# An encoder's attention: sums transposed whole by TensorE, halves added by VectorE, outputs scaled by GpSimd

## The chip, the cores and the metric

The kernel runs on one NeuronCore of a Trainium2 chip. The metric is the device time of one execution in microseconds (us), from launch to end. All arithmetic is in float32; where more than one pass is made, a value is split into a high part (rounded to the fast matmul type fp32r) and the rest.

## The reference

A two-layer encoder over 1024 tokens of width 1024. Each layer normalises x, projects it, and runs 16 heads of width 64 of three kinds: six dense heads (kind A, latent queries and keys with a rotary part), six dilated sliding-window heads (kind B), four neighbourhood heads on a 16 x 64 grid with a bias table (kind C). Their outputs are normalised by kind, multiplied by w_out and added to x; then comes an MLP with a squared ReLU.

```python
def dense_attention(q, k, v):          # kind A
    sc = einsum('bqhd,bkhd->bhqk', q_blk, k) * scale
    p = softmax(sc, axis=-1)
    return einsum('bhqk,bkhd->bqhd', p, v)
# kind C: the same on a window of 16 x 32 keys for each patch of queries, plus a bias
mixed = concat([rms_norm(o_a, g_a), rms_norm(o_b, g_b), rms_norm(o_c, g_c)])
x = x + mixed @ w_out[l]
x = x + square(relu(rms_norm(x, g_mlp[l]) @ w_mlp_in[l])) @ w_mlp_out[l]
```

What is changed lies at the end of the attention of a head: the sum of probabilities times values, its turn back to one query per partition, and the division by the softmax denominator.

## The kernel before

Each engine runs its own instruction list, and semaphores tie them together. In the attention stage of a layer the work is cut into **items**: 128 queries of one head against its keys (1024 keys for A and B, 384 for C). There are 16 heads of 8 items, 128 items in all, and four items make a **block** (NB = 32 blocks). The heads come in the order A C A C A C A C A A B B B B B B, so blocks 0 to 19 are of kinds A and C, blocks 20 to 31 of kind B. All engines walk the same steps `for i in range(STEPS)`.

TensorE does in step i: the scores of item i (L1391, L1400); the transposes of the probabilities of item i-2 (L1414, eight of 128 x 128 for A and B, three for C) into banks 4 and 5; the merge of a block, if one is due (L1456, block b at step 4b+11); and a quarter of the weighing of a block (steps 4b+6 to 4b+9; L1446 for A and B, L1439 for C). A weighing sums, for 512 queries, values times probabilities in bank 6 + b % 2. Its stationary operand holds the high part of the values in columns 0 to 63 and the rest in columns 64 to 127, so the bank holds two halves, one above the other in partitions, which are yet to be added. ScalarE copies the bank to SBUF (`copy_sum`, L827, tile oT). The merge turns it back: four products with oT's 128 x 128 pieces as stationary operand and `pair` as moving one (two identity matrices of 64, one under the other), which transposes and adds the halves at once, giving 4 x 64 columns in the same bank. VectorE then multiplies by the reciprocal of the denominators in `output(b)` (L1113 reciprocal, drain, L1115 product, 256 elements a partition) into the output tile O (kinds A, B) or a staging tile oC (kind C), at its step 4b+12, and counts o_ready. The weighing of block b (part 0) waits for o_ready of block b-2, whose bank it takes.

VectorE also takes the maximum of each item's scores (L1124; L1137 and L1129 with bias or mask), and subtracts the high part of each transposed probability group (L950). ScalarE does the exponentials (L845) and the high parts (L838).

GpSimd's queue serves the C heads. `load_grid_values(l, n)` fetches the values of C head n, gathered by patch, in 16 transfers of 64 KB (L613) into the head buffer that this head's weighing reads; TensorE waits for all 16 (grid_v_in) at part 0 of the head's first block. For all but the first C head it is released by pv_done of the second block of C head n-2, whose values lie in the same place. Next in the queue stand `park_grid(l, n-2)`, eight stores of the finished outputs oC to DRAM (L623), which wait for o_ready, and `read_grid(l, n-2)`, one transfer that brings them back in token order into O (L631), which waits for the stores to land. GpSimd issues no arithmetic in this stage. SyncE's queue loads the features, values and bias of the coming heads (L458 to L475, L444), each released by a count of TensorE's or VectorE's.

Of the kernel before, what the change touches and what calls it, by code (L numbers as in the profile page):

```python
# [5 lines left out]
P = 128  # L6
# [4 lines left out]
HD = 64  # L11
# [76 lines left out]
NB = NI // 4  # L88
GRID_BEFORE = [sum(kind_ == "C" for kind_, _, _ in ITEMS[:n_]) for n_ in range(NI)]
STEPS = NI + 12  # L90
TURN_STEP = [n_ + 2 for n_ in range(NI)]
# [124 lines left out]
def encoder(nc, x_in, wstream, gains, lat_gains, cos_in, sin_in, bias_b, bias_c, ident_in, pair_in, out):  # L216
# [34 lines left out]
    ident = sb("ident", [P, P], f32, "ID")  # L251
# [36 lines left out]
    with ctx:  # L288
# [32 lines left out]
        t_done, t_hi, t_lo = sem("t_done"), sem("t_hi"), sem("t_lo")  # L321
        pv_done, ot_ready, mg_done, o_ready = sem("pv_done"), sem("ot_ready"), sem("mg_done"), sem("o_ready")
# [45 lines left out]
        def merged(b):  # L368

            return ps[:, 4 if b == NB - 1 else 6 + b % 2, 0:4 * HD]  # L370
# [228 lines left out]
        def _(pool):  # L599
# [34 lines left out]
            for l in range(DEPTH):  # L634
# [16 lines left out]
                for n in grids:  # L651
                    load_grid_values(l, n)
                    if n > grids[0]:
                        park_grid(l, n - 2)
                        read_grid(l, n - 2)
                park_grid(l, grids[-1])
                read_grid(l, grids[-1])
# [284 lines left out]
        def _(dve):  # L942
# [74 lines left out]
            for l in range(DEPTH):  # L1017
# [81 lines left out]
                def output(b):  # L1099
# [8 lines left out]
                    if kind == "C":  # L1108
                        o = oC[h % 2][:, q:q + 4, :]
                        done = l * HC + h - HA - HB - 1  # L1110
                        if done > 0:
                            dve.wait_ge(grid_parked, done * 8 * 16)
                    dve.reciprocal(a_rd[:, 4 * b:4 * b + 4], a_den[:, 4 * b:4 * b + 4])  # L1113
                    dve.drain()
                    dve.tensor_tensor(o, merged(b).rearrange("p (t d) -> p t d", d=HD),  # L1115
                                      a_rd[:, 4 * b:4 * b + 4].unsqueeze(2).to_broadcast([P, 4, HD]),
                                      ALU.mult).then_inc(o_ready, 1)
# [149 lines left out]
        def _(pe):  # L1267
# [60 lines left out]
            for l in range(DEPTH):  # L1328
# [89 lines left out]
                def weigh(b, part):  # L1418
# [4 lines left out]
                    if part == 0:  # L1423
                        pe.wait_ge(t_lo, l * NGR + ITEM_GROUPS[4 * b + 3][-1] + 1)
                        n, k = b // 2, b // 2 % 2
                        if kind == "C":
                            pe.wait_ge(grid_v_in, (l * HC + h - HA - HB + 1) * 16 * 16)
                        else:
                            done = sum(kd != "C" for kd, _ in HEADS[k:n + 1:2])
                            pe.wait_ge(value_in[k], (l * VALUE_N[k] + done) * 16)  # L1430
                        if b >= 2:
                            pe.wait_ge(o_ready, l * NB + b - 1)
                            pe.wait_ge(ot_ready, l * NB + b - 1)
# [18 lines left out]
                def merge(b):  # L1452
                    pe.wait_ge(ot_ready, l * NB + b + 1)
                    for k in range(4):
                        c = k * P + (b % 2) * 512
                        last = pe.matmul(merged(b)[:, k * HD:(k + 1) * HD], oT[l % 2][:, c:c + P], pair[:, :],  # L1456
                                         start=True, stop=True)
# [211 lines left out]
```

## Time and profile before

| | us |
|---|---|
| median of 3 runs | 2886.41 (2886.2 to 2886.49) |
| the profiled execution | 2887.97 |
| its span, first to last instruction | 2885.9 |

| engine | busy us | share |
|---|---|---|
| TensorE, matmuls | 2826.7 | 98% |
| VectorE | 1703.3 | 59% |
| ScalarE | 1031.5 | 36% |
| GpSimd | 141.3 | 5% |

The page gives for each engine the time in which an instruction of it ran, then a coarse picture of the span in 40 slices, the DMA queues, the chain of work that ended last, and the costliest groups of instructions by source line. The mean granted clock of TensorE over the span is 0.995 of full speed. The attention stages of the two layers lie at about 283 to 635 us and 1713 to 2065 us. A float32 product that is not a transpose shows two matmul records, a transpose one. A GpSimd or SyncE row on a DMA line is the time for issuing; the transfer lands later.

### The profile page before, as it was taken

How to read it: one execution, taken by the hardware profiler on the slowest of the kernel's cores; microseconds unless marked ns; L12 is line 12 of the kernel's file. 1: busy time of each engine (PE TensorE's matmuls, PEld its weight loads, DVE VectorE, ACT ScalarE, POOL GpSimd, SP SyncE). 2: the span in 40 equal slices, each digit the busy share in tenths (PEclk: the TensorE clock that was granted, in tenths of full speed). 3: DMA queues.
4: the chain of work that ended last, by engine and by line, in shares of the span. 5: the costliest groups of instructions: out<-in, count | busy, mean ns of one | idle time of the engine just before them, and what ended most of it. 6: DMA issues, size and time to landing. Idle time of an engine off the chain costs nothing.

```text
span 2885.9 us, 39374 instructions
## 1 busy us (share of the span) xinstructions
PE 2826.7 (98%) x14512; PEld 2419.5 (84%) x14512; DVE 1703.3 (59%) x2948; ACT 1031.5 (36%) x1894; POOL 141.3 (5%) x253
## 2 busy tenths in 40 slices
PE   8999999999999999999999999999999999999998
PEld 7998888878888888888798988888788888888886
DVE  6642878885555455455666337788755455455455
ACT  5332777773211111111244237778732111111112
POOL 0000230000000000000000012300000000000000
PEclk9999999999999999999999999999999999999999
DMA  5656874322111111111146577743221111111111
GB/s 198 197 180 209 183 188 105 92 71 88 33 56 44 44 58 44 44 52 57 46 179 192 177 217 175 177 103 88 74 73 44 44 58 44 44 53 49 44 51 59
DMA packets 150323, 283.59 MB, mean 98 GB/s; under 512 B 15024, under 2 KB 104752, under 8 KB 140464
## 3 DMA queue, kind: packets, MB, share of 16 engines
q1 hardware_dynamic: 139568, 252.45, 29.3%
q0 software_dynamic: 10624, 29.41, 3.6%
q8 instruction: 80, 1.31, 0.2%
q14 instruction: 51, 0.42, 0.0%
HBM read 208.90 MB, written 72.88 MB: 98 GB/s over the span
## 4 chain that ended last, share of the span: by engine, by line
PE 88%; DVE 4%; issue 3%; ACT 2%; DVEq 1%; DMA 1%; SPq 0%; ACTq 0%
PE ps L1505 24%; PE ps L1320 21%; PE ps L1520 18%; PE ps L1400 8%; PE ps L1414 6%; PE ps L1446 5%; PE ps L1456 2%; PE ps L1280 1%; PE ps L1439 1%; PE ps L1362 1%; DVE x L1232 1%; DMA feats<-tst 1%; DVE vbuf L1219 1%; ACT rbuf L888 1%; PE ps L1391 1%
## 5 line engine op out<-in xcount | busy, mean ns | idle before, releaser
L1520 PE MATMUL ps<-w_dn,hid 128*128 128x512 f32 x3072 | 711.6, 391 | 1.4
L1505 PE MATMUL ps<-hT,w_up 128*128 128x512 f32 x3072 | 702.5, 390 | 3.3 <-DVE hT L950 3.3
L1520 PEld LDWEIGHTS ps<-w_dn,hid 128*128 128x128 f32 x3072 | 574.2, 188 | 131.9 <-DVE x L1232 14.1
L1505 PEld LDWEIGHTS ps<-hT,w_up 128*128 128x128 f32 x3072 | 576.4, 188 | 122.8 <-ACT rbuf L888 3.7
L1320 PE MATMUL ps<-ws,hT 128*128 128x384 f32 (+3 forms) x2688 | 518.9, 352 | 6.4 <-DVE hT L950 5.3
L1320 PEld LDWEIGHTS ps<-ws,hT 128*128 128x128 f32 x2688 | 466.3, 191 | 38.1 <-DVE hT L950 5.7
L1232 DVE TENSOR_TENSOR x<-ps,x 128x512 f32<-128x512 f32 x512 | 342.8, 689 | 225.5 <-PE ps L1520 224.7
L1219 DVE TENSOR_TENSOR vbuf<-rbuf 128x512 f32<-128x512 f32 x128 | 88.6, 692 | 370.9 <-ACT rbuf L888 370.9
L838 ACT ACTIVATE pT<-ps 128x512 fp32r<-128x512 f32 (+1 forms) x448 | 240.3, 582 | 138.5 <-PE ps L1414 136.3
L950 DVE TENSOR_TENSOR pT<-ps,pT 128x512 fp32r<-128x512 f32 (+1 forms) x448 | 281.4, 664 | 6.7 <-ACT pT L838 5.8
L888 ACT ACTIVATE rbuf<-ps 128x512 f32<-128x512 f32 x128 | 76.6, 598 | 553.9 <-PE ps L1505 553.9
L845 ACT ACTIVATE prob<-ps,a_nm 128x1024 f32<-128x1024 f32 (+1 forms) x256 | 252.6, 987 | 30.7 <-DVE a_nm L1141 12.5
L874 ACT ACTIVATE w_dn<-raw 128x2048 fp32r<-128x2048 f32 x32 | 61.3, 1917 | 555.8 <-PE ps L1520 555.8
L1414 PE MATMUL ps<-ident,prob 128*128 128x128 f32 x1728 | 232.1, 273 | 0.8
L1414 PEld LDWEIGHTS ps<-ident,prob 128*128 128x128 f32 x1728 | 202.0, 140 | 34.3 <-issue 3.4
L1400 PE MATMUL ps<-head 128*128 128x512 f32 x768 | 227.4, 398 | 2.4 <-ACT prob L845 2.4
L1446 PE MATMUL ps<-pT,head 128*128 128x512 f32 x768 | 224.3, 415 | 1.8 <-DVE pT L950 1.8
L1400 PEld LDWEIGHTS ps<-head 128*128 128x128 f32 x768 | 139.5, 189 | 30.6 <-ACT prob L845 3.2
L1446 PEld LDWEIGHTS ps<-pT,head 128*128 128x128 f32 x768 | 130.5, 190 | 20.9 <-DVE pT L950 4.4
L1124 DVE TENSOR_REDUCE a_nm<-ps 128x1 f32<-128x1024 f32 x96 | 117.3, 1222 | 51.4 <-PE ps L1400 49.2
L1129 DVE CUSTOM_DVE_ANT_0 ps<-ps,tabB 128x1024 f32<-128x1024 f32 x96 | 118.1, 1230 | 38.4 <-PE ps L1400 36.0
L950 DVE TENSOR_TENSOR w_dn<-raw,w_dn 128x2048 fp32r<-128x2048 f32 x32 | 73.3, 2292 | 39.3 <-ACT w_dn L874 39.3
(87 smaller groups left out, 2201.6 us busy)
## 6 DMA issues: line engine op xcount, KB each, us to landing
raw<-in_wstream SPq DMA_DIRECT2D x76, 1024.0 KB, 4.8
head<-feats SPq DMA_DIRECT2D x192, 256.0 KB, 6.2
feats<-tst SPq DMA_DIRECT2D x128, 192.0 KB, 2.6
values<-vst POOLq DMA_DIRECT2D x32, 384.0 KB, 3.2
head<-values SPq DMA_DIRECT2D x24, 512.0 KB, 3.9
biasC<-in_bias_c SPq DMA_DIRECT2D x16, 768.0 KB, 11.5
raw<-in_wstream SPq DMA_DIRECT2D x12, 768.0 KB, 6.1
x_park<-x SPq DMA_DIRECT2D x16, 512.0 KB, 8.5
```

The lines of the kernel that those rows point to most:

```text
L838: act.activation(pT[:, b % 2, HI, k0:k0 + nk, (it % 4) * P:(it % 4 + 1) * P], ps[:, 4 + g % 2, 0:nk * P].rearrange("p (k s) -> p k s", s=P ...
L845: act.activation(probability(l, i), score(i), ACT.Exp, bias=a_nm[:, i:i + 1], scale=-1.0 if ITEMS[i][0] == "B" else 1.0, accum_out=a_den[: ...
L950: return dve.tensor_tensor(out_lo, full, words(hi), ALU.subtract)
L1129: dve.tensor_tensor_reduce(out=score(i), in0=score(i), in1=tabB[:, 896 - P * q:896 - P * q + SEQ], scale=1.0, scalar=-NEG, op0=ALU.add, op ...
L1219: dve.tensor_tensor(vbuf[:, k % 2, :], rbuf[:, k % 2, :], rbuf[:, k % 2, :], ALU.mult)
L1232: dve.tensor_tensor(x[:, s, cols], ps[:, 2 + m % 4, :], x[:, s, cols], ALU.add)\
L1320: last = pe.matmul(out_, a, b, start=(n0 + n == 0), stop=(n == len(mms) - 1 and kts[1] == KT))
L1400: last = pe.matmul(ps[:, b0 + kh, :], a, b, start=(k == 0), stop=(k == len(mm) - 1))
L1414: last = pe.transpose(ps[:, 4 + g % 2, j * P:(j + 1) * P], probability(l, i)[:, c:c + P], ident[:, :])
L1446: last = pe.matmul(bank, hb[:, 4096 + kt * P:4096 + (kt + 1) * P], pT[:, b % 2, w, kt, :], start=(part == 0 and kt == 0 and w == 0), stop= ...
L1505: last = pe.matmul(ps[:, k % 2, :], w_up[slot_of(l, 1 if first else 0)][:, w1, kt, ft * P:(ft + 1) * P], hT[:, w2, kt, sh * 512:(sh + 1) * ...
L1520: last = pe.matmul(ps[:, 2 + m % 4, :], hid[slot_of(l + 1, slot)][:, w1, ft, s * P:(s + 1) * P], w_dn[slot_of(l, 0 if last_group else 1)][ ...
```

## The change

For blocks of kinds A and C (`whole(b)`, WHOLE = 20 a layer) the merge becomes four plain transposes of 128 columns with the identity, filling the whole bank of 512 columns. The halves then lie side by side, and VectorE adds them while it reads the bank, with a tensor_reduce over 2 x 256 elements a partition, into O or oC, unscaled; the drain after it counts the new semaphore o_sum, which is what TensorE's weighing two blocks on now waits for. GpSimd waits for o_sum, multiplies the 256 elements in place in SBUF by the reciprocals, and counts o_ready. In GpSimd's queue the 20 products are put in block order; the fetch of the next C head's values, the parking and the return stand behind the product of the second block of a C head. The fetch for the first C head stays ahead of all. Blocks of kind B stay as they were, but for one wait in the first of them.

```diff
@@ -88,6 +88,7 @@
 NB = NI // 4
 GRID_BEFORE = [sum(kind_ == "C" for kind_, _, _ in ITEMS[:n_]) for n_ in range(NI)]
 STEPS = NI + 12
+WHOLE = sum(ITEMS[4 * b_][0] in "AC" for b_ in range(NB))
 TURN_STEP = [n_ + 2 for n_ in range(NI)]
 WEIGH_STEP = [TURN_STEP[4 * b_ + 3] + 1 for b_ in range(NB)]
 
@@ -319,6 +320,7 @@
         biasc_in = [sem(f"biasc_in{k}") for k in range(2)]
         s_done, mx_ready, p_ready = sem("s_done"), sem("mx_ready"), sem("p_ready")
         t_done, t_hi, t_lo = sem("t_done"), sem("t_hi"), sem("t_lo")
+        o_sum = sem("o_sum")
         pv_done, ot_ready, mg_done, o_ready = sem("pv_done"), sem("ot_ready"), sem("mg_done"), sem("o_ready")
         up_tile, relu_done, hid_ready = sem("up_tile"), sem("relu_done"), sem("hid_ready")
         down_tile, down_free = sem("down_tile"), sem("down_free")
@@ -367,7 +369,20 @@
 
         def merged(b):
 
-            return ps[:, 4 if b == NB - 1 else 6 + b % 2, 0:4 * HD]
+            return ps[:, 4 if b == NB - 1 else 6 + b % 2, :]
+
+        def reciprocals(b):
+
+            return a_rd[:, 4 * b:4 * b + 4].unsqueeze(2).to_broadcast([P, 4, HD])
+
+        def output_of(b):
+
+            kind, h, q = ITEMS[4 * b]
+            return oC[h % 2][:, q:q + 4, :] if kind == "C" else O[:, q:q + 4, h * HD:(h + 1) * HD]
+
+        def whole(b):
+
+            return ITEMS[4 * b][0] in "AC"
 
         def score(i):
 
@@ -648,13 +663,20 @@
                     pool.wait_ge(vst_out[k], (l + 1) * 16 * (len(VSTAGED) // 2))
                     hold(pool)
                 grids = [n for n in range(NH) if HEADS[n][0] == "C"]
-                for n in grids:
-                    load_grid_values(l, n)
-                    if n > grids[0]:
-                        park_grid(l, n - 2)
-                        read_grid(l, n - 2)
-                park_grid(l, grids[-1])
-                read_grid(l, grids[-1])
+                load_grid_values(l, grids[0])
+                weighed = 0
+                for b in range(NB):
+                    if not whole(b):
+                        continue
+                    pool.wait_ge(o_sum, l * WHOLE + weighed + 1)
+                    weighed += 1
+                    pool.tensor_tensor(output_of(b), output_of(b), reciprocals(b), ALU.mult).then_inc(o_ready, 1)
+                    n = b // 2
+                    if n in grids and b % 2:
+                        if n < grids[-1]:
+                            load_grid_values(l, n + 2)
+                        park_grid(l, n)
+                        read_grid(l, n)
 
 
         @block.scalar
@@ -1111,10 +1133,15 @@
                         if done > 0:
                             dve.wait_ge(grid_parked, done * 8 * 16)
                     dve.reciprocal(a_rd[:, 4 * b:4 * b + 4], a_den[:, 4 * b:4 * b + 4])
-                    dve.drain()
-                    dve.tensor_tensor(o, merged(b).rearrange("p (t d) -> p t d", d=HD),
-                                      a_rd[:, 4 * b:4 * b + 4].unsqueeze(2).to_broadcast([P, 4, HD]),
-                                      ALU.mult).then_inc(o_ready, 1)
+                    if whole(b):
+                        dve.tensor_reduce(o, merged(b).rearrange("p (t w d) -> p t d w", w=2, d=HD), axis=AX.X, op=ALU.add)
+                        dve.drain().then_inc(o_sum, 1)
+                    else:
+                        dve.drain()
+                        if whole(b - 1):
+                            dve.wait_ge(o_ready, l * NB + b)
+                        dve.tensor_tensor(o, merged(b)[:, 0:4 * HD].rearrange("p (t d) -> p t d", d=HD),
+                                          reciprocals(b), ALU.mult).then_inc(o_ready, 1)
 
                 for i in range(STEPS):
                     if i < NI:
@@ -1428,8 +1455,11 @@
                         else:
                             done = sum(kd != "C" for kd, _ in HEADS[k:n + 1:2])
                             pe.wait_ge(value_in[k], (l * VALUE_N[k] + done) * 16)
+                        if 2 <= b < WHOLE + 2:
+                            pe.wait_ge(o_sum, l * WHOLE + b - 1)
+                        elif b >= 2:
+                            pe.wait_ge(o_ready, l * NB + b - 1)
                         if b >= 2:
-                            pe.wait_ge(o_ready, l * NB + b - 1)
                             pe.wait_ge(ot_ready, l * NB + b - 1)
                     if kind == "C":
                         c, w = part // 2, part % 2
@@ -1453,8 +1483,11 @@
                     pe.wait_ge(ot_ready, l * NB + b + 1)
                     for k in range(4):
                         c = k * P + (b % 2) * 512
-                        last = pe.matmul(merged(b)[:, k * HD:(k + 1) * HD], oT[l % 2][:, c:c + P], pair[:, :],
-                                         start=True, stop=True)
+                        if whole(b):
+                            last = pe.transpose(merged(b)[:, k * P:(k + 1) * P], oT[l % 2][:, c:c + P], ident[:, :])
+                        else:
+                            last = pe.matmul(merged(b)[:, k * HD:(k + 1) * HD], oT[l % 2][:, c:c + P], pair[:, :],
+                                             start=True, stop=True)
                     last.then_inc(mg_done, 1)
 
                 for i in range(STEPS):
```

## Rows read from the trace of the kernel before

**Rows 1.** The page: busy time, share of the span, instructions.

```profile
PE 2826.7 (98%) x14512; PEld 2419.5 (84%) x14512; DVE 1703.3 (59%) x2948; ACT 1031.5 (36%) x1894; POOL 141.3 (5%) x253
```

**Rows 2.** Windows: one A and one C head, then B heads; columns named in the first line.

```profile
core 0: us, PE busy (x) PEld busy (x) DVE busy (x) ACT busy (x) POOL busy (x), PEclk, DMA share, GB/s
...
330.00:369.00 39.00, 38.91 (x250) 34.05 (x249) 31.10 (x65) 28.41 (x61) 14.35 (x26) 1.00 0.80 189
...
540.00:600.00 60.00, 60.00 (x367) 51.96 (x366) 50.82 (x91) 47.17 (x87) 0.00 (x0) 1.00 0.33 80
```

**Rows 3.** Timeline of TensorE: start, length, engine, line, operation; a merge.

```profile
436.17 1.04 PE L1414 MATMUL ps<-ident,prob 128*128 128x128 f32 x8
436.96 0.66 PE L1439 MATMUL ps<-pT,head 128*128 128x256 f32 x4
...
438.89 1.04 PE L1414 MATMUL ps<-ident,prob 128*128 128x128 f32 x8
439.77 1.00 PE L1456 MATMUL ps<-pair,oT 128*128 128x64 f32 x8
440.58 0.36 PE L1439 MATMUL ps<-pT,head 128*128 128x256 f32 x1
```

**Rows 4.** Timeline of GpSimd in the same pair, [idle before <- releaser].

```profile
368.79 8.69 POOL L613 DMA_DIRECT2D head<-values  x16 [17.41 <-PE ps L1439]
379.42 4.74 POOL L623 DMA_DIRECT2D grid_out<-oC  x8 [1.94 <-DVE oC L1115]
390.38 0.94 POOL L631 DMA_DIRECT2D O<-grid_out  x1 [6.22 <-DMA grid_out<-oC]
```

**Rows 5.** Timelines: VectorE output, TensorE use, and two first fetches by GpSimd.

```profile
378.46 0.17 DVE L1113 RECIPROCAL a_rd<-a_den 128x4 f32<-128x4 f32 x1
378.70 0.42 DVE L1115 TENSOR_TENSOR oC<-ps,a_rd 128x256 f32<-128x256 f32 x1
...
388.61 0.68 PE L1439 MATMUL ps<-pT,head 128*128 128x256 f32 x4
...
286.58 8.69 POOL L613 DMA_DIRECT2D head<-values  x16 [6.71 <-DMA values<-cvst]
...
1717.05 8.68 POOL L613 DMA_DIRECT2D head<-values  x16 [7.27 <-DMA values<-cvst]
```

**Rows 6.** Line L613, last two transfers of a fetch: start, landing; at 377, 295, 1725.

```profile
L613 POOL DMA_DIRECT2D head<-values x2: 549/550/552, 376.4 to 376.9; - x2
...
DMA to landing us min/median/max: 7.3/7.7/8.1
...
L613 POOL DMA_DIRECT2D head<-values x2: 549/549/549, 294.2 to 294.7; - x2
...
DMA to landing us min/median/max: 2.9/3.3/3.8
...
L613 POOL DMA_DIRECT2D head<-values x2: 549/549/549, 1724.6 to 1725.2; - x2
...
DMA to landing us min/median/max: 2.5/2.5/2.5
```

**Rows 7.** Groups by line and shape: busy, mean ns | idle before.

```profile
L1124 DVE TENSOR_REDUCE a_nm<-ps 128x1 f32<-128x1024 f32 x96 | 117.3, 1222 | 51.4 <-PE ps L1400 49.2
...
L1115 DVE TENSOR_TENSOR O<-ps,a_rd 128x256 f32<-128x256 f32 x48 | 20.4, 425 | 4.3 <-issue 0.9
```

**Rows 8.** A window of 2 us, DMA share in the column before the last.

```profile
384.00:386.00 2.00, 2.00 (x12) 1.74 (x11) 0.81 (x3) 0.90 (x3) 0.15 (x1) 1.00 1.05 232
```

**Rows 9.** TensorE gaps (timeline) and clock (windows, column before DMA share) behind them.

```profile
638.37 1.60 PE L1320 MATMUL ps<-ws,hT 128*128 128x512 f32 x4 [2.63 <-DVE hT L950]
639.00:643.00 4.00, 4.00 (x13) 3.11 (x12) 2.21 (x7) 1.82 (x7) 0.00 (x0) 0.58 0.47 145
...
1548.85 0.87 PE L1362 MATMUL ps<-ident,stage 128*128 128x128 f32 x3 [4.14 <-ACTq L777]
1549.00:1555.00 6.00, 6.00 (x25) 6.00 (x25) 4.52 (x11) 2.95 (x5) 0.54 (x1) 0.61 0.54 162
```

## The prediction

> **What bounds the kernel now.** I read the page's busy shares first: TensorE is busy for 98% of the span [rows 1]. So time falls if TensorE gets less to do, and rises by every microsecond in which it is made to wait. Next came the windows over the attention stage, where the whole change lies. A head of kind A and a head of kind C together take 39.0 us, and TensorE is busy for 38.9 of them; VectorE for 31.1, GpSimd for 14.4 [rows 2]. TensorE runs there without a gap, so it cannot catch up on anything it loses. Last I read the timelines of VectorE, GpSimd and TensorE round one such pair, to see what GpSimd's queue is released by and how long before its use each transfer lands [rows 4, 5, 6].
>
> **TensorE: 40 merges are shortened.** WHOLE is 20 of the 32 blocks (the heads of kinds A and C), in each of two layers. Now a merge is 8 matmul records of L1456, two for each of its four products; L1414's transposes of the same type and 128 columns show one record each. In the timeline eight transposes followed by a merge run from 438.89 to 440.58, 1.69 us; eight transposes followed by the weighing run from 436.17 to 436.96, 0.79 us, or 0.099 each [rows 3]. Twelve transposes in a row would take 1.19 us. A merge thus saves 1.69 - 1.19 = **0.50 us**. The low bound is 0.81 us for the merge alone (439.77 to 440.58) less four transposes at 0.11 (0.88 us for the eight ahead of it): 0.37. I take 0.50, as it counts the change of instruction kinds as well: 40 x 0.50 = **-20 us** (low bound -15). All of it is on the path, because TensorE has no gaps here.
>
> **VectorE: 40 longer outputs.** The product of 256 elements costs 0.42 us; the reduction reads 512. From 1024 elements reduced in 1.22 us and 256 in 0.42 [rows 7], about 1.04 ns for an element, it takes 0.69 us (bounds 0.42 and 1.22, the strided read not being shown). One wait for the reciprocal goes, one drain comes. That is +0.27 us per block, 1.1 us per pair: VectorE rises from 31.1 to 32.2 of some 37 us. What covers it is VectorE's own idle time, since TensorE runs gapless with VectorE at 85% in the B heads too (50.8 of 60 us) [rows 2]. I cost it at nothing; without cover it is 40 x 0.27 = 11 us. The bank is freed by VectorE's count about where it was; TensorE asks for it at the weighing two blocks on, several steps later, so this wait is not late.
>
> **GpSimd: 40 multiplications, and a new order of its queue.** The trace has no GpSimd arithmetic of this size. VectorE's 0.42 us for the same shape bounds it from below, the 1.22 us reduction, the longest row near it, stands in from above; I take the middle, 0.8 us, as neither is near. (The Trainium skill, GPSIMD Engine Reference, section 3.1, gives 4497 ns for 2048 elements of such a product, so some 0.56 us plus dispatch by proportion, an estimate; by it the sum below would be about 1 us lower. No run here shows it yet.) The multiplications themselves delay nobody on TensorE. What matters is what is queued behind them. The wait for o_sum of block 2n+1 and its product now stand **ahead of the 16 transfers that fetch the values of the next C head** (L613). Before, these were released when the weighing of that block was done, and only then came the wait for VectorE's output.
>
> Follow one pair [rows 4, 5]. Now: transfers issued from 368.79, released by TensorE, each 0.55 us, 8.69 us in all; VectorE's product of the block at 378.70 to 379.12; GpSimd goes on with the parking at 379.42, 0.30 us later; TensorE begins the weighing that needs the values at 388.61. The last two transfers are issued at 376.4 and 376.9 and land 7.3 and 8.1 us later, the last at 385.0, only 3.6 us ahead of their use. After the change: the reduction starts 0.08 earlier (no drain before it), at 378.62, ends at 379.31; drain 0.1, hand-over 0.30, product 0.8, next instruction 0.1: first issue at 380.6, **11.8 us later** than 368.79.
>
> How long does the fetch take from there? Bounds: 16.2 us (368.79 to 385.0), when it shares the DMA engines with the next A head's features, and 10.6 us in the second layer's first fetch (1717.05 to the last issue at 1725.2 plus 2.5) [rows 5, 6]. SyncE issues the next A head's feature transfers while the present fetch is under way, and with both in flight the engines are still full from 384 to 386 [rows 8]; without it they will be through sooner, and the next group is released only by scores that stand behind the stalled weighing. So I take the less crowded fetch of the first layer's start, 294.7 + 3.8 - 286.58 = 11.9, as **12 us**: landed at 392.6, seen at 392.7. TensorE, one merge earlier, is there at 388.1. **Stall 4.6 us.** The bounds are 2.8 (10.6 us of fetch, 0.42 of product) and 9.2 (16.2 and 1.2). This happens for the second, third and fourth C head of each layer, six times (the first fetch stays where it was): **+28 us**. The other released rounds have the same gaps (timeline of GpSimd: 8.68 us of issue, then parking, each time) [rows 4]. Parking and the return read move later too, and the products of the next A head queue behind them until about 401; only the first B block's output and the output norm wait for those, many blocks on, so nothing is due. SP's queue is not changed.
>
> (The Trainium skill, DMA: Bandwidth & Descriptors, section "Anatomy of one DMA — SWDGE (gpsimd) path", fits a GpSimd transfer at 2.0 us plus its bytes over 436 GB/s; for 64 KB that is an estimate of 2.15 us behind the last issue, a fetch of 10.8 us and a sum lower by 7 us. Rows 6 have 2.5 at best and 8.1 when the engines are full.)
>
> **The clock.** Behind a gap of TensorE of 2.63 us, ahead of L1320, the granted clock is 0.58 on average over the 4 us from 639 on, a mix of 0.50 (1.2 GHz) and 1.00 (2.4 GHz); behind one of 4.14 us it is 0.61 over the 6 us from 1549 on [rows 9]. So a stall of 4.6 us should cost clock too. The first loses 4 x 0.42 = 1.7 us, the second 6 x 0.39 = 2.3. I take 1.7 each, six times: **+10 us** (bounds 0 and 14).
>
> **Sum.** -20 + 28 + 10 = +18 us on the profiled execution's 2887.97 us (span 2885.9) gives 2906; the median of the three runs shown is 1.6 us below that execution, so I forecast **2904 us**.
>
> **Rivals.**
> 1. *The fetch stays crowded.* If it keeps its 16.2 us in the new place, the stall is 4.6 + 4.2 = 8.8, six times 53, less 20, plus 10: +43, **2929 us**. For it: the DMA engines are full in most of the pair. Against it: what crowded them is released by TensorE's steps and stands still with it. Chance 0.12.
> 2. *Short stalls, clock kept.* With the lower bounds, 6 x 2.8 = 17 us of stall, half the clock loss (5), less 20: +2, **2888 us**, no measurable change. For it: the second layer's first fetch. Chance 0.15.
> 3. *The wait is hidden after all*, because the values land before TensorE asks for them: -20 us, **2866 us**. It would need the fetch to be released some 5 us earlier than VectorE's timeline says. This is the rival on the other side; it decides at a stall below 2.3 us each (14 us in all), from where the time falls measurably. Against it: 11.8 us of delay against 3.6 of slack, and at most 5.6 back from emptier engines. Chance 0.08.
> 4. *VectorE becomes the bound* in the steps that pair A scores with C sums and its 32.2 us a pair are no longer covered [rows 2]. Then the 11 us come on top: **2915 us**. Against it: VectorE's idle time there. Chance 0.05.
> That the transposes are no cheaper than the products would take away up to 20 us of gain, 2924; the rows speak clearly against it, chance 0.02.
>
> **Numbers.** My forecast (2896 to 2915) has a chance of 0.58. A change under 0.2%, 5.8 us, cannot be told from none. Slower by more: forecast, rivals 1 and 4 and the last, 0.77; within: rival 2, 0.15; faster: 0.08. The range takes in rival 2's edge and the longer fetches: 2888 to 2925.
>
> **What would show it.** 192 of the 512 records of the merge product left (24 merges of B blocks); idle time of TensorE (PE or PEld) ahead of L1439, six times, 3 to 6 us, put down to a transfer into head; fetches issued some 12 us after the weighing that released them before; the granted clock under 1.00 in windows right behind these gaps; VectorE's new group near 0.7 us and GpSimd's near 0.8. I am wrong if TensorE shows no such gap, if the fetch lands in well under 10 us, or if the clock stays at 1.00 through the gaps.

## The result and the profile after

| | before | after |
|---|---|---|
| median of 4 runs, us | 2886.45 (2886.2 to 2887.11) | 2908.40 (2904.27 to 2910.53) |
| the profiled execution, us | 2887.97 | 2904.27 |
| its span, us | 2885.9 | 2902.5 |
| mean granted clock of TensorE | 0.995 | 0.991 |
| attention, layer 1 / layer 2, us | 341.1 / 341.3 | 352.8 / 350.1 |

The changed kernel takes 1.0073 times the time (interval 1.006 to 1.0085), 22 us more. The last line of the table is the time from the first to the last score group of a layer's attention stage in the profiled execution. The stages grew by 11.7 and 8.8 us, together 20.5. The rest of the program, which the change doesn't touch, differs by a few us from one execution to the next (here it was 3.9 us shorter). I use the attention stages to take the cause apart, and medians to compare whole kernels.

The page first: 160 of TensorE's matmul records are gone and its busy time fell by 5 us, while the span grew by 17 [rows 1]. So the time went into waits and into a slower clock.

```profile
PE 2821.3 (97%) x14352; PEld 2408.1 (83%) x14352; DVE 1712.0 (59%) x2948; ACT 1032.3 (36%) x1894; POOL 165.8 (6%) x293
```

Groups by line and shape (busy us, mean ns | idle before): merges, VectorE's reduction, GpSimd's product.

```profile
L1487 PE MATMUL ps<-ident,oT 128*128 128x128 f32 x160 | 26.3, 291 | 0.0
...
L1489 PE MATMUL ps<-pair,oT 128*128 128x64 f32 x192 | 24.3, 269 | 1.6 <-ACT oT L849 1.6
...
L1137 DVE TENSOR_REDUCE O<-ps 128x256 f32<-128x512 f32 x24 | 15.8, 660 | 0.0
...
L673 POOL TENSOR_TENSOR O<-O,a_rd 128x256 f32<-128x256 f32 x24 | 14.8, 616 | 139.6 <-DVEq L1138 139.4
```

A merge in TensorE's timeline (start, length, engine, line, operation) takes 0.36 us (341.20 to 341.56), where the old one took 0.81 (439.77 to 440.58) [rows 3]. And a new gap of 0.57 us stands in brackets ahead of a group of transposes that wait for ScalarE's probabilities:

```profile
338.98 0.52 PE L1441 MATMUL ps<-ident,prob 128*128 128x128 f32 x3 [0.57 <-ACT prob L867]
...
341.20 0.60 PE L1487 MATMUL ps<-ident,oT 128*128 128x128 f32 x4
341.56 0.71 PE L1476 MATMUL ps<-pT,head 128*128 128x512 f32 x2
```

GpSimd's timeline in a pair: the product, behind it the 16 transfers, behind these the parking. The fetch was released by TensorE before [rows 4]; now it waits for the product.

```profile
337.18 0.61 POOL L673 TENSOR_TENSOR oC<-oC,a_rd 128x256 f32<-128x256 f32 x1 [10.57 <-DVEq L1138]
337.74 8.70 POOL L628 DMA_DIRECT2D head<-values  x16
346.42 4.15 POOL L638 DMA_DIRECT2D grid_out<-oC  x7
```

The last three transfers of that fetch land 2.6 to 4.2 us after their issue, and TensorE begins the weighing that reads them right after the last one (345.9 + 4.2 = 350.1). The trace puts the gap down to "issue" and not to the landing, but TensorE goes on 0.09 us behind the last landing in all six fetches. The same gap in the next pair:

```profile
L628 POOL DMA_DIRECT2D head<-values x3: 549/549/552, 344.8 to 345.9; - x3
...
DMA to landing us min/median/max: 2.6/3.1/4.2
```

```profile
346.17 0.49 PE L1441 MATMUL ps<-ident,prob 128*128 128x128 f32 x3
350.20 0.65 PE L1469 MATMUL ps<-pT,head 128*128 128x256 f32 x4 [3.55 <-issue]
...
392.71 1.08 PE L1469 MATMUL ps<-pT,head 128*128 128x256 f32 x4 [3.06 <-issue]
```

The four matmul records behind the second gap take 1.08 us where those behind the first take 0.65: the clock has fallen by then. Windows behind the stalls, with the granted clock in the third column from the right:

```profile
351.00:354.00 3.00, 3.00 (x14) 2.91 (x14) 1.34 (x4) 1.10 (x3) 1.34 (x3) 0.50 0.35 112
393.00:398.00 5.00, 5.00 (x21) 4.61 (x21) 1.34 (x4) 1.11 (x3) 2.69 (x5) 0.50 0.59 132
437.00:443.00 6.00, 5.93 (x22) 5.48 (x23) 1.33 (x4) 1.10 (x3) 2.34 (x4) 0.51 0.56 127
1792.00:1795.00 3.00, 3.00 (x15) 2.89 (x15) 1.34 (x4) 1.10 (x3) 1.49 (x2) 0.57 0.34 69
1834.00:1838.00 4.00, 4.00 (x29) 3.65 (x30) 1.61 (x5) 1.21 (x4) 1.05 (x2) 1.00 0.57 141
1876.00:1880.00 4.00, 4.00 (x19) 3.77 (x19) 1.34 (x4) 1.10 (x3) 1.85 (x3) 0.57 0.49 102
```

There are six stalls, at the second, third and fourth C head of each layer: 3.55, 3.06, 3.81, 3.79, 3.41 and 3.88 us, 21.5 in all. At five of them the clock stood at its lower level, 1.2 GHz, for 3.4 or 6.8 us; each time of 6.8 us began 1.0 us before the stall's end. Behind the stalls it was low for 21.9 us in all, at half speed, which cost 10.9 us. The forecast had these two terms. It had no third one, which VectorE's timeline shows:

```profile
336.33 0.17 DVE L1135 RECIPROCAL a_rd<-a_den 128x4 f32<-128x4 f32 x1
336.41 0.66 DVE L1137 TENSOR_REDUCE oC<-ps 128x256 f32<-128x512 f32 x1
337.37 0.57 DVE L1164 CUSTOM_DVE_ANT_0 ps<-ps,biasC 128x384 f32<-128x384 f32 x1 [0.30 <-issue]
```

The same place in the kernel before:

```profile
339.48 0.17 DVE L1113 RECIPROCAL a_rd<-a_den 128x4 f32<-128x4 f32 x1
339.72 0.42 DVE L1115 TENSOR_TENSOR oC<-ps,a_rd 128x256 f32<-128x256 f32 x1
340.06 0.56 DVE L1137 CUSTOM_DVE_ANT_0 ps<-ps,biasC 128x384 f32<-128x384 f32 x1
```

VectorE's next instruction, the biased scores and their maximum, starts 1.04 us after the reciprocal's start instead of 0.58. Of the 0.46 us more, 0.30 is an empty engine: the drain behind the reduction. At nine of a layer's 20 whole blocks the delay goes through ScalarE's exponential to TensorE, which gets the next scores' probabilities about 0.46 us later (the gap of 0.57 above is one). At all nine, VectorE's next work is scores of kind C or B, with a bias or a mask. Where a plain maximum of kind A scores follows, at ten blocks a layer, the engine is empty for 0.12 us only, and TensorE loses nothing there. VectorE's timeline at such a place:

```profile
325.14 0.17 DVE L1135 RECIPROCAL a_rd<-a_den 128x4 f32<-128x4 f32 x1
325.23 0.66 DVE L1137 TENSOR_REDUCE oC<-ps 128x256 f32<-128x512 f32 x1
326.00 1.22 DVE L1151 TENSOR_REDUCE a_nm<-ps 128x1 f32<-128x1024 f32 x1
```

Of the 18 places that lose, 6 lie where a stall follows at once and hides them; 12 x 0.47 = 5.6 us stay.

The terms for both stages: -18.2 (40 merges x 0.456) + 21.5 + 10.9 + 5.6 = **+19.8 us**, measured +20.5.

### The profile page after: what moved, and what is told of

Read it like the earlier page. It is cut to its first block, busy times and chain, and to the rows that moved or that the text cites. A ratio compares the mean times of both kernels' runs of the same rounds, so it can differ in the third digit from the quotient of the medians.

```text
span 2902.5 us, 39096 instructions
## 1 busy us (share of the span) xinstructions
PE 2821.3 (97%) x14352; PEld 2408.1 (83%) x14352; DVE 1712.0 (59%) x2948; ACT 1032.3 (36%) x1894; POOL 165.8 (6%) x293
## 3 DMA queue, kind: packets, MB, share of 16 engines
q8 instruction: 79, 1.29, 0.2%
## 4 chain that ended last, share of the span: by engine, by line
PE 86%; DVE 6%; issue 4%; ACT 2%; DMA 1%; DVEq 1%; ACTq 0%; SPq 0%
PE ps L1538 24%; PE ps L1347 21%; PE ps L1553 18%; PE ps L1427 7%; PE ps L1441 6%; PE ps L1476 5%; PE ps L1307 1%; PE ps L1469 1%; PE ps L1389 1%; DVE x L1259 1%; DVE vbuf L1246 1%; PE ps L1487 1%; PE ps L1418 1%; DVE pT L972 1%; ACT rbuf L910 1%
## 6 DMA issues: line engine op xcount, KB each, us to landing
biasC<-in_bias_c SPq DMA_DIRECT2D x16, 768.0 KB, 10.2
```

## The experiments

The theory: the fetch is late because it stands behind VectorE's output and GpSimd's product in the queue, TensorE waits for it and then loses clock; without that the change gains. The main rival was that something else in the new kernel is slow, and the stall hides it. A second question came with the trace: what the drain costs. Each attention figure below is the change of a layer's stage against before, for the two layers.

**The fetch alone put back ahead.** In GpSimd's queue of the changed kernel:

```diff
+                    if n in grids[:-1] and b % 2:
+                        load_grid_values(l, n + 2)
                     pool.wait_ge(o_sum, l * WHOLE + weighed + 1)
...
-                        if n < grids[-1]:
-                            load_grid_values(l, n + 2)
```

> The changed kernel with one thing undone: the fetch of the next C head's values stands again ahead of the wait for the second block's sum, released by the weighing as before. Theory (the late fetch makes all the loss): no TensorE gap ahead of the C head's weighing, clock 1.00 through the attention, and what is left is the gain of the merges, 40 x 0.456 = 18.2 us, less what VectorE's longer output hands on to TensorE, 12 places of 0.47 us = 5.6 us: 2886.4 - 12.6 = 2874 us (2872 to 2876). Rival (GpSimd's products or the new counts cost time by themselves): 2886 us or more. Rival (merges gain nothing by themselves): 2892 us.

Measured: 2876.98 us (2873.94 to 2882.41), ratio to before 0.9969 (0.9957 to 0.9982); attention -4.5 / -4.5. The one line's place is worth 31 us, more than the whole loss. TensorE's timeline at the weighing that had stalled:

```profile
348.23 0.68 PE L1469 MATMUL ps<-pT,head 128*128 128x256 f32 x4 [0.32 <-DVE pT L972]
```

0.32 us are left (0.67 at one of the six places) and the clock stays at 1.00. The time is 3 us above the expected 2874, outside its bounds: with the stalls gone, all 18 of the places where the output delays TensorE count, 18 x 0.47 = 8.5 us. 2886.45 - 18.2 + 8.5 = 2876.75.

**The late fetch alone, in the kernel before.** Merges and products stay as they were:

```diff
                 for n in grids:
+                    if n > grids[0]:
+                        pool.wait_ge(o_ready, l * NB + 2 * (n - 2) + 2)
                     load_grid_values(l, n)
```

> The kernel before with one thing alone: the fetch of the next C head's values waits for VectorE's output of the second block as well, as in the changed kernel. Merges, VectorE and products as before. Theory: fetch issued at about 379.4 instead of 368.8 in the pair shown, 12 to 12.7 us to its landing, TensorE there at 388.6: six stalls of 2.9 to 3.5 us (17 to 21 us) and 8 to 14 us of lower clock: 2911 to 2921 us. Rival (a delay without the product of 0.6 us and the longer reduction still fits into the slack): 2886 us. Rival (stalls, but no cost of clock): 2903 to 2907 us.

Measured: 2908.48 us (2899.12 to 2922.01), ratio 1.0079 (1.0051 to 1.0106); attention +8.8 / +8.8. So this wait by itself makes a loss as large as the whole change's. In the changed kernel it costs more, 32.4 us of stalls and clock, part of which the merges' gain pays. The time was a little below the expectation, and the parts came out otherwise: the stalls are only 1.67, 1.57, 2.28, 2.60, 1.29 and 1.32 us, because each fetch took 10.5 to 11.9 us instead of 12.4 or so, and the clock fell behind the third and the fourth alone, for 6.8 us each (10.7 + 6.8 = 17.5 us for both stages, measured 17.6). Why the fetch is shorter here is taken up below.

**The stall filled with useless products.** The changed kernel with 13 matmuls ahead of the wait for the values, so that the wait is there but TensorE isn't idle:

```diff
+                            if h > HA + HB and b % 2 == 0:
+                                pe.wait_ge(o_sum, l * WHOLE + b - 1)
+                                pe.wait_ge(ot_ready, l * NB + b - 1)
+                                for r in range(FILL):
+                                    pe.matmul(bank, hb[:, 0:P], hb[:, 1024:1536], start=True, stop=True)
                             pe.wait_ge(grid_v_in, (l * HC + h - HA - HB + 1) * 16 * 16)
```

> The changed kernel, with 13 matmuls of 128x512 (about 0.23 us each, 3.0 us) put ahead of TensorE's wait for the late fetch, for the second, third and fourth C head; they write the bank that the weighing then overwrites, so they change no value. They fill most of the six gaps with work of no use. Theory (about 11 us of the loss are lower clock behind the gaps): granted clock 1.00 throughout the attention, gaps of 0.1 to 0.9 us left, 2908.4 - 11 = 2897 us (2895 to 2900). Rival (the clock falls cost nothing beyond the gap, or stay): 2908 us or more.

Measured: 2894.14 us (2892.69 to 2897.57), ratio 1.0028 (1.0019 to 1.0038), 1 us below the expected bounds; attention +4.8 / +4.9. Timeline of TensorE, then a window over nearly all of the first stage (clock third from the right):

```profile
346.74 3.24 PE L1459 MATMUL ps<-head 128*128 128x512 f32 x13 [0.32 <-DVE pT L973]
349.98 0.68 PE L1475 MATMUL ps<-pT,head 128*128 128x256 f32 x4
```

```profile
300.00:640.00 340.00, 332.76 (x2013) 284.44 (x2011) 276.75 (x504) 254.72 (x499) 61.09 (x104) 1.00 0.50 118
```

The wait for the data is not shorter, yet the kernel is 14 us faster than without the filler. The stages of the profiled execution are 10.8 us shorter, against 10.9 us of clock loss worked out above. So the clock loss is a real term, and it comes from TensorE's idleness and not from the fetch.

**The drain removed.** From the first experiment's kernel, the reciprocal and the reduction each count a semaphore of their own, and GpSimd waits for both:

```diff
+                    pool.wait_ge(o_inv, l * WHOLE + weighed + 1)
                     pool.wait_ge(o_sum, l * WHOLE + weighed + 1)
...
+                        inverse.then_inc(o_inv, 1)
-                        dve.tensor_reduce(o, merged(b).rearrange("p (t w d) -> p t d w", w=2, d=HD), axis=AX.X, op=ALU.add)
-                        dve.drain().then_inc(o_sum, 1)
+                        dve.tensor_reduce(o, merged(b).rearrange("p (t w d) -> p t d w", w=2, d=HD), axis=AX.X, op=ALU.add)\
+                           .then_inc(o_sum, 1)
```

> As e1_fetch_first, and the drain behind VectorE's reduction is gone: the reduction counts o_sum itself, the reciprocal counts a semaphore of its own, GpSimd waits for both. Theory (the drain leaves VectorE empty for 0.3 us per block, and 12 of the 40 blocks lie where TensorE waits for the next maximum): 0.3 to 0.35 us less at 12 places, so 3.6 to 4.2 us below e1_fetch_first, 2870 us. Rival (the length of the reduction, 0.66 us for 0.42, makes the delay): within 1 us of e1_fetch_first.

> e4_no_drain once more, beside e10_thirty_whole on the same chip: 2870 us (2868 to 2872), 9 us above e10_thirty_whole by the theory, 0 to 4 us above it by the rival.

Measured: 2870.45 us (2868.15 to 2872.28), ratio 0.9945 (0.9928 to 0.9961), and on another chip 2869.91 (2866.45 to 2871.43), ratio 0.9938 (0.9924 to 0.9951); attention -8.9 / -9.0 and -8.8 / -8.9. VectorE's timeline:

```profile
336.32 0.17 DVE L1136 RECIPROCAL a_rd<-a_den 128x4 f32<-128x4 f32 x1
336.40 0.66 DVE L1139 TENSOR_REDUCE oC<-ps 128x256 f32<-128x512 f32 x1
336.98 0.56 DVE L1166 CUSTOM_DVE_ANT_0 ps<-ps,biasC 128x384 f32<-128x384 f32 x1
```

The next instruction starts 0.66 us after the reciprocal instead of 1.04, so 0.38 of the 0.46 us was the drain and 0.08 the longer reduction. The stages are 8.7 us shorter than with the drain (medians 6.5 and 7.1). That is more than 18 x 0.38 = 6.8 us: the traces show 0.4 us given back behind the first block of each layer too, and 0.7 at one place of each. With this the 40 merges' 18.2 us are nearly all there: 17.8 in the stages.

**Is it the merge?** The same kernel with the old pair merge for every block; VectorE copies the result (0.39 us) and GpSimd scales it as before:

```diff
+                        dve.tensor_copy(o, merged(b)[:, 0:4 * HD].rearrange("p (t d) -> p t d", d=HD)).then_inc(o_sum, 1)
```

> As e4_no_drain, but the merge is the old one, four products with pair that add the halves; VectorE copies 256 elements out of the bank and GpSimd scales them. Theory (the merge alone makes the gain: 0.81 us against 0.36 on TensorE, 40 times): e4_no_drain + 18 = 2888 us, so within 2 us of the kernel before. Rival (part of the gain comes from VectorE's or GpSimd's new roles): clearly below 2884 us.

Measured: 2884.76 us (2881.16 to 2888.14), ratio 0.9994 (0.9985 to 1.0004); attention -1.4 / -1.6. Some 3 us below what I expected: dropping the drain between reciprocal and product, and a copy in place of the product, give back 1.5 us per layer by themselves. The merges with the reduction are then worth 7.4 us per layer, 0.37 each: 0.456 on TensorE, less what of the longer reduction reaches it.

**Is GpSimd needed?** The same kernel with the product on VectorE behind the reduction, and a drain between them:

```diff
+                        dve.drain()
+                        dve.tensor_tensor(o, o, reciprocals(b), ALU.mult).then_inc(o_ready, 1)
```

> As e4_no_drain, but VectorE scales the added sums itself (drain, then a product in place in SBUF); GpSimd has no arithmetic. Theory (VectorE's output lies on TensorE's path at 18 of 40 blocks, where every 0.1 us more is handed on): 0.3 us of drain and 0.4 us of product more at 18 places, e4_no_drain + 12.6 = 2883 us. Rival (VectorE's idle time covers the product, GpSimd's help is worth nothing): 2870 to 2872 us.

Measured: 2885.41 us (2882.02 to 2890.31), ratio 0.9994 (0.9985 to 1.0004); attention -0.5 / -0.8. VectorE's next instruction starts 1.18 us after the reciprocal instead of 0.66. The product (0.42 us) and the drain on VectorE cost 15 us over 40 blocks and take the gain away, 2 us more than I expected: not only the 18 places lose, but most of the other blocks too, about 0.33 us each. So VectorE's time between steps is not free, though TensorE ran without a gap beside it.

**The late fetch without the drain.** The changed kernel as it was, the fetch behind the product, but with the drain gone as above. I expected the drain's 5.6 us and a shorter delay of the fetch.

> The changed kernel, fetch late as it is, with the drain behind the reduction gone as in e4_no_drain. Theory: 12 places outside the stalls give 0.47 us back (5.6 us), and each of six fetches starts 0.3 us earlier (1.8 us); six stalls of 3 to 3.9 us and the lower clock stay: 2908.4 - 7 = 2901 us, with the scatter of the changed kernel. Rival (the drain matters only where nothing else is late): 2906 us or more.

Measured: 2909.97 us (2907.88 to 2911.64), ratio 1.0082 (1.0065 to 1.0099); attention +11.6 / +11.5. **A clear miss**: nothing was gained. Timeline of TensorE:

```profile
345.68 0.49 PE L1443 MATMUL ps<-ident,prob 128*128 128x128 f32 x3
350.93 1.09 PE L1471 MATMUL ps<-pT,head 128*128 128x256 f32 x4 [4.75 <-issue]
```

The stalls are 4.5 to 4.8 us, all six, 28.1 us in all. At each the clock was low for 6.8 us, from inside the stall on; 4.1 to 4.9 us of that lie behind it, which costs 13.4 us in all. Windows in the first stall and behind it, clock third from the right:

```profile
348.40:350.90 2.50, 0.00 (x0) 0.00 (x1) 0.00 (x0) 0.00 (x0) 2.50 (x5) 0.50 0.91 246
351.00:355.00 4.00, 4.00 (x18) 3.90 (x19) 1.34 (x4) 1.10 (x3) 1.65 (x3) 0.50 0.27 81
```

Less the 17.8 us gained without stalls, that is +23.7, measured +23.1. Two things make the longer stalls. What TensorE gains between a fetch's release and its use it waits for at the fetch, and six of my twelve places, those behind blocks 3, 7 and 11 of each layer, lie there, which I had overlooked. And the fetch itself takes 12.9 to 13.2 us, against 12.4 on average with the drain, though it starts at the same time (337.67 against 337.74).

**Its stall filled.** To tell the longer fetch from the clock, the same with 18 useless products as above:

> As e8_late_no_drain, with 18 matmuls of 128x512 (4.1 us) of no use ahead of the wait for the late fetch, as e3_fill has 13. e8_late_no_drain came out 9 us above its expectation, with gaps of 4.5 to 4.8 us and six falls of the clock. Theory (its loss against the expectation is the lower clock behind longer gaps; the places outside the stretch between release and use do give 12 x 0.4 us back): clock 1.00, e3_fill - 4.8 = 2889 to 2891 us. Rival (the fetch itself ends later and takes all of the drain's gain, clock or not): 2894 us or more.

Measured: 2898.11 us (2897.27 to 2900.64), ratio 1.0037 (1.0024 to 1.0049); attention +5.6 / +5.3. The rival of that expectation held: the clock is 1.00 throughout the stages, and the time is still 11 us above before (2887.15 us beside it), because the fetch is as long as without the filler, and because only six of the twelve places lie outside the stretch between release and use.

```profile
348.49 4.38 PE L1461 MATMUL ps<-head 128*128 128x512 f32 x18
353.26 0.67 PE L1477 MATMUL ps<-pT,head 128*128 128x256 f32 x4 [0.40 <-DMA head<-values]
```

Here the trace names the transfer as releaser. Three times (4.38 + 0.40) less the 8.9 us gained is +5.4, as measured.

**What lengthens the fetch?** SyncE issues one transfer of 512 KB, the next A head's values, at the time of the fetch's last issues. SyncE's timelines of the late-fetch kernel alone, of the changed kernel, and of the one without the drain:

```profile
387.90 0.38 SPq L475 DMA_DIRECT2D head<-values  x1
```

```profile
346.00 0.38 SPq L490 DMA_DIRECT2D head<-values  x1
```

```profile
345.52 0.38 SPq L490 DMA_DIRECT2D head<-values  x1
```

The fetches of these kernels began at 379.26, 337.74 and 337.67, so SyncE's transfer is issued 8.64, 8.26 and 7.85 us into them, and they take 10.8, 12.4 and 13.2 us (means of the six fetches 11.0, 12.4 and 13.1). GpSimd is busy issuing the last of the 16 from 8.15 to 8.70 us into the fetch. So the large transfer comes near the end of that issue in the first kernel, inside it in the second, ahead of it in the third. My reading is that the last of the 16 then waits for it. To test this, SyncE was made to wait for the fetch in the changed kernel:

```diff
+                if n >= 4 and HEADS[n - 1][0] == "C":
+                    sp.wait_ge(grid_v_in, (l * HC + HEADS[n - 1][1] - HA - HB + 1) * 16 * 16)
                 sp.dma_start(hb[:, 4096:5120].rearrange("p (t d) -> p t d", d=P),
```

> The changed kernel, with one wait more in SyncE's queue: the 512 KB of values for the A head behind a C head are issued only when that C head's late fetch has landed (third and later A heads of the first eight). In e8 and e12 the fetch took 13.1 us, in the changed kernel 12.4, in e2 10.8; SyncE issued those values 7.8, 8.3 and 8.6 us after the fetch's start. Theory (the values run in front of the last transfers of the fetch): fetch 10.5 to 11 us, six stalls shorter by 1.5 us (9 us) and less low clock: 2895 to 2900 us. Rival (it is something else that lengthens the fetch): fetch 12 us and more, 2905 us or more.

Measured: 2888.71 us (2885.29 to 2894.64), ratio 1.0008 (0.9998 to 1.0018); attention +1.6 / -0.3. That is 6 us and more below the expected bounds, a miss on the good side. The fetches take 10.5 to 10.8 us, the last of the 16 lands 2.3 to 2.7 us after its issue (3.7 to 4.5 in the changed kernel), and the stalls are 1.67 to 2.01 us, 11.1 in all. What I had not counted is that the clock then fell behind one stall of the six only, for 3.4 us. Stalls and clock are 12.8 us instead of 32.4, and that is the 19.7 us by which the median fell.

```profile
L630 POOL DMA_DIRECT2D head<-values x2: 549/549/549, 347.3 to 347.9; - x2
...
DMA to landing us min/median/max: 2.5/2.6/2.6
```

```profile
350.63 0.65 PE L1471 MATMUL ps<-pT,head 128*128 128x256 f32 x4 [1.97 <-DVE pT L974]
```

The trace names VectorE here, but the last landing is at 350.53, 0.10 us before TensorE goes on, as at the other five.

Windows behind three stalls of the same kernel:

```profile
350.00:354.00 4.00, 3.37 (x23) 3.15 (x24) 1.80 (x5) 1.76 (x6) 3.16 (x6) 1.00 0.65 177
390.00:396.00 6.00, 5.76 (x37) 5.14 (x38) 3.69 (x9) 2.82 (x7) 2.98 (x6) 1.00 0.85 211
430.00:436.00 6.00, 5.92 (x31) 5.44 (x32) 2.33 (x6) 1.80 (x6) 2.61 (x5) 0.72 0.85 204
```

**More blocks whole.** If 0.37 to 0.46 us a merge can be had, the B blocks have it too. From the kernel without the drain (fetch first), 31 of the 32 blocks of a layer:

```diff
-WHOLE = sum(ITEMS[4 * b_][0] in "AC" for b_ in range(NB))
+WHOLE = NB - 1
...
-            return ITEMS[4 * b][0] in "AC"
+            return b < WHOLE
```

> As e4_no_drain, and the blocks of kind B, all but the last, are turned whole, added by VectorE and scaled by GpSimd as well (31 of 32 blocks a layer instead of 20). Theory: 22 more merges shortened by 0.456 us, VectorE idle for 15% in the B heads and TensorE without gaps there: 2870.5 - 10 = 2860.5 us. Rival (VectorE's 0.25 us more per B block is handed on to TensorE as in the A and C heads): half or less of that gain, 2866 to 2871 us.

Measured: 2867.40 us (2865.36 to 2869.25), ratio 0.9933 (0.9917 to 0.995); attention -12.6 / -12.9. The stages gained 3.8 us more per layer, but most of it was lost right behind them, where the output norm starts. GpSimd, VectorE, ScalarE and TensorE there:

```profile
612.61 0.61 POOL L677 TENSOR_TENSOR O<-O,a_rd 128x256 f32<-128x256 f32 x1 [9.72 <-DVE O L1139]
616.96 2.53 POOL L677 TENSOR_TENSOR O<-O,a_rd 128x256 f32<-128x256 f32 x1 [3.74 <-DVE O L1139]
...
616.74 2.28 DVE L973 TENSOR_TENSOR ws<-raw,ws 128x2048 fp32r<-128x2048 f32 x1
...
619.52 0.52 ACT L710 ACTIVATE hn<-O 128x384 f32<-128x384 f32 x1 [1.83 <-POOL O L677]
...
621.95 1.34 PE L1491 MATMUL ps<-pair,oT 128*128 128x64 f32 x8 [3.15 <-ACT oT L850]
```

The product of the last whole block runs beside VectorE's subtraction of 2048 elements and takes 2.53 us instead of 0.61. ScalarE's output norm waits 1.83 us for it; ScalarE's next copy of a sum stands behind that norm, and TensorE waits 3.15 us, with the clock low for 10.2 us after it, in both layers. One block fewer avoids the meeting:

```diff
-WHOLE = NB - 1
+WHOLE = NB - 2
```

> As e9_all_whole, but the last two blocks of a layer stay as before, so that no GpSimd product is waited for where the attention hands over to the output norm (in e9_all_whole that product took 2.53 us beside VectorE's 2048-wide subtraction and TensorE idled 3.15 us there). Theory: 10 merges a layer more than e4_no_drain, 20 x 0.456 = 9 us less than it, no gap over 1 us at the hand-over: 2860 to 2863 us. Rival (the last blocks' products are late in any case, or VectorE's addition is handed on in the B heads): 2867 us or more.

Measured: **2860.55 us (2858.99 to 2861.38), ratio to before 0.9908 (0.9893 to 0.9923)**; attention -12.5 / -12.8. Its last product takes 0.61 us, and TensorE's gap there is 0.75. The kernel without the drain, run beside it, took 2869.91 us, so ten more merges a layer gained 9.4 us, where the theory said 9. It is the fastest of all these kernels, 26.7 us under the one before and 48 us under the one of the change.

## Why the prediction was right, point by point

The forecast was 2904 us in 2888 to 2925, slower; measured 2908.4. The mechanism held, and the sum came out nearly right although three of its terms did not: two too large, one missing. That these cancel to 2 us is luck.

- *What bounds the kernel.* Right. Every loss of TensorE's in attention appears in the time: stalls, clock, give-backs and merges sum to 19.8 of 20.5 us.
- *The merge.* 0.50 us forecast, 0.456 measured (0.813 to 0.356): 18.2 us instead of 20. It lies between the low bound and the value taken. I had counted as saved the 0.09 us by which eight transposes ahead of a merge run longer than eight ahead of a weighing (0.88 against 0.79) [rows 3]. They run as long in the changed kernel (0.87 to 0.89). The four new ones cost 0.09 each.
- *VectorE's output.* Its length was right (0.69 forecast, 0.66 measured). **That it costs nothing was wrong.** I named VectorE's idle time as cover, from shares over windows [rows 2]. The delay counts by where it falls: between the maximum of one item's scores and that item's transposes there is no slack at 18 of the 40 places. I had also counted a drain at 0.1 us of wait ahead of the count; it leaves VectorE empty for 0.30 or more at 20 places and 0.12 at the others. The missing term is 5.6 us here and 8.5 without the stalls. The rival "VectorE becomes the bound" (11 us, chance 0.05) had the longer output handed on to TensorE, but neither the drain nor the place: it named steps with scores of kind A, and there nothing was lost.
- *GpSimd's product.* 0.8 forecast between 0.42 and 1.22, measured 0.61. (The Trainium skill, GPSIMD Engine Reference, section 3.1, whose row is of an add of two tensors of 2048 elements, by proportion gave an estimate of 0.56 us; this trace agrees, 0.61.)
- *When the fetch starts.* 380.6 forecast, 380.75 measured for that pair, but this agreement is a coincidence: the pair itself comes 0.9 us later in the changed kernel. Counted from the reciprocal, 2.14 us were forecast (from 378.46) and 1.40 measured (from 379.35). The product was 0.2 us shorter than taken, and it begins 0.1 us behind the reduction, where I had 0.4 for drain and hand-over.
- *How long it takes.* 12 us forecast, 12.38, 11.87, 12.65, 12.61, 12.23 and 12.69 measured. Right in size; the reason given, less crowding than in the row of 16.2, was only half of it. What remains above 10.6 is one SyncE transfer, as was shown by moving it behind the fetch. The row from which I took the 12 us has no such transfer beside it, so that it came so near is partly luck. (The Trainium skill's fit for a GpSimd transfer, DMA: Bandwidth & Descriptors, "Anatomy of one DMA — SWDGE (gpsimd) path", gave an estimate of 10.8 us for a fetch. The changed kernel's trace doesn't agree, 12.4; the kernel in which nothing stands ahead of it does, 10.5 to 10.8.)
- *The stalls.* 4.6 us forecast, 3.1 to 3.9 measured, 21.5 instead of 28. Per stall that is 3.6 instead of 4.6. The fetch starts 0.7 us earlier behind VectorE's output than forecast and takes 0.4 us longer, and TensorE arrives 0.7 us later: I moved it by one merge only, and it came later by the give-backs that I had costed at nothing. Where the drain is removed the stalls are 4.5 to 4.8 us, 0.7 of that by the longer fetch.
- *The clock.* 10 us forecast, 10.9 in the trace. I had 1.7 us at each of six stalls; it was 1.7 at three, 2.9 at two and nothing at one. Filling them with work gave 14 us back in the median, and 12 in the kernel without the drain.
- *The products queued behind parking.* Right that nobody was due. The late products of the next A head kept no one waiting.
- *The rivals.* The 2866 us of "the wait is hidden after all" needs the fetch earlier. With it released as before the measured value is 2877, or 2870 without the drain, so it was low by the missing term. "Short stalls, clock kept" (2888) is what happens when SyncE's transfer is out of the way: 2888.7. That it is the same number is chance: it has stalls of 1.7 to 2.0 us and not 2.8, and VectorE's term of 5.6 us, which the rival left out; and it needed another edit.

What stays open: why the clock fell at five of six stalls of 3 to 4 us and not at the fifth (3.41 us, when it did at one of 3.06), and which part of the landing time of the last transfers is queueing on the DMA engines and which at the memory. No run tells these apart.

## What to carry to other kernels

When work is added to a queue that also issues transfers, ask for every transfer behind it how early it was due: here a wait for VectorE's output and a product of 0.6 us, which the fetch behind them did not need, cost 31 us by their place, and moving one call turned a loss into a gain. An engine with idle time covers nothing at the place where its result is next in the chain; look there, at the instruction that comes after. A count on the instruction itself was cheaper here than a drain. A gain ahead of a fixed arrival becomes waiting, so remove the late transfer before judging any other part.

## What the hardware showed that I had not expected

- A drain behind VectorE's 0.66 us reduction leaves the engine empty for 0.30 us ahead of the biased or masked scores, and for 0.12 ahead of a plain maximum: the next instruction starts 1.04 or 0.86 us after the reciprocal's start with it and 0.66 without.
- GpSimd's product of 256 elements took 0.61 to 0.63 us at the 60 other places and 2.53 us beside a VectorE subtraction of 2048 elements whose two inputs lie in SBUF. That such instructions of VectorE contend with GpSimd for its SBUF interfaces is what the Trainium skill says (GPSIMD Engine Reference, sections 1 and 8); the trace agrees, and gives it a size: the product ended 0.5 us behind VectorE's instruction (619.49 and 619.02). It was seen once per layer and not varied, so the cause is argued.
- One transfer of 512 KB from SyncE moved the end of a fetch of sixteen 64 KB transfers from 11.0 to 12.4 to 13.1 us (means of six), by being issued 0.8 us earlier in all. With it issued behind the last landing the fetch took 10.5 to 10.8.
- At stalls of TensorE of 1.3 to 2.0 us the granted clock mostly stayed at 1.00 (one fall in ten, at 2.0). It fell at both of 2.3 and 2.6 us, at five of six of 3.1 to 3.9 us in the changed kernel, and at all six of 4.5 to 4.8 us. With the stalls filled with useless products it fell at none.
